# Context half of the second layer's latent attention, moved to the first stage of a two-layer transformer kernel

### What is the reference?

```python
h_ctx = modulate(rms_norm(ctx, norm1_g[layer]), m_ctx[0], m_ctx[1])
...
mc = mla_qkv(zc[4], zc[5], zc[6], mla_q_norm_g, mla_w_uq, mla_kv_norm_g, mla_w_ukv, None)
att_lat = mla_attention(ml[0], ml[1], jnp.concatenate([mc[2], ml[2]], axis=1),
                        jnp.concatenate([mc[3], ml[3]], axis=1), jnp.concatenate([mc[4], ml[4]], axis=1))

def mla_qkv(cq, ckv, kr, q_norm_g, w_uq, kv_norm_g, w_ukv, rope_fn):
    ...
    kv = (rms_norm(ckv, kv_norm_g) @ w_ukv).reshape(B, L, N_MLA_HEADS, MLA_QK_NOPE + MLA_V_DIM)
    k_nope, v = kv[..., :MLA_QK_NOPE], kv[..., MLA_QK_NOPE:]
    k_rope = kr[:, :, None, :]
    ...
```

### What does the change do?

The first stage gets two more weight units, `ck` and `ukv` of the second layer. The context rows are loaded behind the third unit, normalised and turned before the dilated loop; their latents, keys and values are computed between the heads of the loop and in the output projection, and are kept in SBUF until the mixer. The mixer computes these products for the token rows alone, its keys lie in two tiles, so the logits against them are made in two halves of 256 columns, and its ring has 4 slots: slots 2 and 3 hold `in_rows`, `rk_rows`, `ret` and the token keys. The load of the first layer norm's rows waits for the last head's logits, that of the second's for the router's. ScalarE and VectorE get the evacuations that belong to the new products.

```diff
-        rk_rows = B(9).rearrange("p (t d) -> p t d", t=TC)
+        rk_rows = ring[:, 3 * SLOT:3 * SLOT + BUF].rearrange("p (t d) -> p t d", t=TC)
...
-        in_rows = ring[:, 5 * SLOT:6 * SLOT].rearrange("p (j d) -> p j d", j=4)
+        in_rows = ring[:, 2 * SLOT:3 * SLOT].rearrange("p (j d) -> p j d", j=4)
...
-        ret = pool[:, 9 * BUF:11 * BUF].rearrange("p (t c) -> p t c", t=TC)
+        ret = ring[:, 3 * SLOT:4 * SLOT].rearrange("p (t c) -> p t c", t=TC)
...
-        knT = pool[:, 9 * BUF:11 * BUF].rearrange("p (h t) -> p h t", h=MH)
-        mv = [B(3).rearrange("p (j c) -> p j c", j=2), B(5).rearrange("p (j c) -> p j c", j=2)]
+        knT = [w.rearrange("p (h t) -> p h t", h=MH) for w in (B(9), ring[:, 2 * SLOT:2 * SLOT + BUF])]
+        mv = [w.rearrange("p (j c) -> p j c", j=2) for w in (B(10), B(3))]
...
+        unit_a("ck", cols(a["w_in_2"][0], OFF["ck"], CKR), 8, CKR)
         ada_units(2)
+        unit_a("ukv", cols(a["mla_w_ukv_2"][0], 0, 2048), 2, 2048)
...
-        PLACE = {"a": (0, 1, 2, 3, 4, 5), "m1": (2, 3, 4, 5, 0, 1), "b": (2, 3, 4, 0, 1), "m2": (5, 1, 2, 3, 4, 0)}
+        PLACE = {"a": (0, 1, 2, 3, 4, 5), "m1": (4, 5, 0, 1, 2, 3), "b": (4, 5, 0, 1), "m2": (3, 2, 5, 0, 1, 4)}
         BEFORE = {"a": {}, "m1": {j: ("a", len(units_a) - 6 + j) for j in range(SLOTS)},
-                  "b": {n: ("m1", j) for n, j in enumerate((0, 1, 2, 4, 5))},
-                  "m2": {j: ("b", len(units_b) - 6 + j) for j in range(1, SLOTS)}}
+                  "b": {n: ("m1", n) for n in range(4)},
+                  "m2": {0: ("rows", 0), 1: ("rows", 1), **{j: ("b", len(units_b) - 6 + j) for j in range(2, SLOTS)}}}
...
+            pe.wait_ge(*stage("ctxn_ready"))
+            transposes("cT", ctx_rows, 4, among=4)
             ada_round(1)
             sb_values(3)
-            in_values("v_dl")
...
+            def context_latent(t):
+                n = UA["ck"]
+                w = part("a", n, KC, CKR)
+                landed("a", n)
+                pe.wait_ge(S("ctxT_ready"), 8)
+                ps = open_tile(pe, ("ckc", t), bank=(6, 4)[t])
+                for k in range(KC):
+                    i = mm(ps[:, 0:CKR], ctxT[:, k, t * P:(t + 1) * P], w[:, k, :], start=(k == 0), stop=(k == KC - 1))
+                filled(i, ("ckc", t))
+                if t == 1:
+                    multiplied("a", n, ("ckc", 1))
+
+            def turn_context_latent():
+                pe.wait_ge(S("ckc_ready"), 2)
+                ps = open_tile(pe, "ckcT", bank=6)
+                for c in range(2):
+                    for t in range(TC):
+                        i = tp(ps[:, c * T + t * P:c * T + (t + 1) * P], ckn_c[:, t, c * P:(c + 1) * P], ident)
+                filled(i, "ckcT")
+
+            def context_keys(hp, bank):
+                n = UA["ukv"]
+                w = part("a", n, 2, 2048)
+                landed("a", n)
+                pe.wait_ge(S("cknTc_ready"), 2)
+                ps = open_tile(pe, ("knc", hp), bank=bank)
+                for e in range(2):
+                    f = (2 * hp + e) * (NOPE + MV)
+                    for k in range(2):
+                        i = mm(ps[:, e * T:(e + 1) * T], w[:, k, f:f + NOPE], cknT_c[:, k, :], start=(k == 0), stop=(k == 1))
+                filled(i, ("knc", hp))
+
+            def context_values(t, g, bank):
+                n = UA["ukv"]
+                w = part("a", n, 2, 2048)
+                ps = open_tile(pe, ("mvc", t, g), bank=bank)
+                for k in range(2):
+                    heads = w[:, k, :].rearrange("p (h f) -> p h f", h=MH)[:, 4 * g:4 * g + 4, NOPE:]
+                    i = mm(ps[:, :].rearrange("p (h f) -> p h f", h=4), cknT_c[:, k, t * P:(t + 1) * P], heads,
+                           start=(k == 0), stop=(k == 1))
+                filled(i, ("mvc", t, g))
+                if t == 1 and g == 1:
+                    multiplied("a", n, ("mvc", 1, 1))
...
+            n = UA["v_dl"]
+            by_rows([("v_dl", 0)], "a", n, part("a", n, KC, 512), [(xT, 0)], 512, among=4, last=False)
             dl_logits(0)
+            by_rows([("v_dl", 1)], "a", n, part("a", n, KC, 512), [(xT, 1)], 512, among=4)
+            context_latent(0)
             for h in range(HEADS + 1):
                 if h == 1:
                     ada_turn(1)
-                if h == 4:
+                    context_latent(1)
+                if h == 5:
+                    turn_context_latent()
                     ada_round(2)
+                if h == 6:
+                    context_keys(0, 6)
+                    context_keys(1, 4)
                 if h == 7:
                     ada_turn(2)
                     pe.wait_ge(*stage("y_sb_ready"))
                     transposes("yT", y_rows, 2, among=4)
+                    context_keys(2, 6)
+                if h == 8:
+                    context_keys(3, 4)
+                    context_values(0, 0, 6)
                 if h + 1 < HEADS:
                     dl_logits(h + 1)
                 if h < HEADS:
                     dl_turn(h)
+                if h == 1:
+                    pe.wait_ge(S("v_ready"), 4)
                 if h > 0:
                     dl_values(h - 1)
...
+            context_values(0, 1, 4)
+            context_values(1, 0, 6)
             pe.wait_ge(*stage("y_ready"))
-            transposes("yT", y_rows, 2, first=2, at=(4, 6))
+            transposes("yT", y_rows, 2, first=2, at=(5, 7))
+            context_values(1, 1, 4)
             pe.wait_ge(S("yT_ready"), 8)
             half_proj("wo1", "a", WOUT0, yT, 0, 1, (0, 1), range(4))
 
-            pe.wait_ge(*stage("ctxn_ready"))
-            transposes("cT", ctx_rows, 4, at=(4, 5, 6, 7))
...
-            by_rows([("ck", j) for j in range(4)], "b", n, part("b", n, KC, CKR), both, CKR)
+            by_rows([("ck", t) for t in range(TC)], "b", n, part("b", n, KC, CKR), [(latT, t) for t in range(TC)], CKR)
...
-            for h in range(MH):
-                ps = open_tile(pe, ("kn", h))
-                for k in range(2):
-                    f = h * (NOPE + MV)
-                    i = mm(ps[:, :], w[:, k, f:f + NOPE], cknT[:, k, :], start=(k == 0), stop=(k == 1))
-                filled(i, ("kn", h))
-            for j in range(4):
+            for hp in range(MH // 2):
+                ps = open_tile(pe, ("kn", hp))
+                for e in range(2):
+                    f = (2 * hp + e) * (NOPE + MV)
+                    for k in range(2):
+                        i = mm(ps[:, e * T:(e + 1) * T], w[:, k, f:f + NOPE], cknT[:, k, :], start=(k == 0), stop=(k == 1))
+                filled(i, ("kn", hp))
+            for t in range(TC):
                 for g in range(2):
-                    ps = open_tile(pe, ("mv", j, g))
+                    ps = open_tile(pe, ("mv", t, g))
                     for k in range(2):
                         heads = w[:, k, :].rearrange("p (h f) -> p h f", h=MH)[:, 4 * g:4 * g + 4, NOPE:]
-                        i = mm(ps[:, :].rearrange("p (h f) -> p h f", h=4), cknT[:, k, j * P:(j + 1) * P], heads,
+                        i = mm(ps[:, :].rearrange("p (h f) -> p h f", h=4), cknT[:, k, t * P:(t + 1) * P], heads,
                                start=(k == 0), stop=(k == 1))
-                    filled(i, ("mv", j, g))
-            multiplied("b", n, ("mv", 3, 1))
+                    filled(i, ("mv", t, g))
+            multiplied("b", n, ("mv", 1, 1))
...
                 for e in range(2):
-                    mm(ps[e][:, :], qnT[:, 2 * hp + e, t * P:(t + 1) * P], knT[:, 2 * hp + e, :], start=True, stop=False)
+                    half = slice(e * ROPE, (e + 1) * ROPE)
+                    mm(ps[e][:, :], qrT[half, hp, t * P:(t + 1) * P], krT[half, :], start=True, stop=False,
+                       skip_group_check=True)
                 for e in range(2):
-                    half = slice(e * ROPE, (e + 1) * ROPE)
-                    filled(mm(ps[e][:, :], qrT[half, hp, t * P:(t + 1) * P], krT[half, :], start=False, stop=True),
-                           ("s", 2 * p + e))
+                    for w in range(2):
+                        i = mm(ps[e][:, w * T:(w + 1) * T], qnT[:, 2 * hp + e, t * P:(t + 1) * P], knT[w][:, 2 * hp + e, :],
+                               start=False, stop=True, skip_group_check=True)
+                    filled(i, ("s", 2 * p + e))
...
+                    if phase == "a" and n == 2:
+                        sp.dma_start(ctx_rows, a["ctx_2"][0].rearrange("(t p) d -> p t d", p=P)).then_inc(S("ld_ctx"), 16)
...
+            for h in range(HEADS):
+                if h == 2:
+                    context_square(0)
+                    context_square(1)
+                if h == 6:
+                    context_turned()
+                    ada_out(2)
+                if h == 7:
+                    context_keys_out(0)
...
+            for hp in (2, 3):
+                context_keys_out(hp)
+            for t in range(TC):
+                for g in range(2):
```

(167 more changed lines are left out.)

37 lines of the change are left out of this document (11 added, 26 removed).

### What did one profiled run look like?

The page is one execution under the profiler, slowest core; times in us unless marked ns, Lnnn a source line. Parts: engine busy times, 40 slices in busy tenths (PEclk is TensorE's granted clock), DMA queues, the critical chain, the costliest instruction groups (busy, mean ns, idle before and its releaser), DMA issues.

```text
span 2273.2 us, 23094 instructions
## 1 busy us (share of the span) xinstructions
PE 2163.1 (95%) x9089; PEld 931.8 (41%) x9089; DVE 468.2 (21%) x1031; ACT 347.1 (15%) x521; POOL 34.2 (2%) x56
## 2 busy tenths in 40 slices
PE   8999899999998999999999999999999999999997
PEld 6755333222236465645445533333333333333332
DVE  0225211111113311001044322112222112221113
ACT  1411111111111032211023211111111111111111
POOL 2000000000000000000000000000000000000000
PEclk9978899999999999999999999999999999999999
DMA  9673699999996313233340479999999999999994
GB/s 364 259 309 154 255 429 428 429 429 428 429 428 253 116 70 111 88 111 132 115 165 8 157 293 429 428 427 429 427 419 429 427 422 426 429 422 426 428 422 200
DMA packets 78937, 713.18 MB, mean 314 GB/s; under 512 B 6091, under 2 KB 8384, under 8 KB 38544
## 3 DMA queue, kind: packets, MB, share of 16 engines
q1 hardware_dynamic: 76896, 707.20, 75.2%
q0 software_dynamic: 2000, 5.41, 0.7%
HBM read 711.53 MB, written 1.06 MB: 313 GB/s over the span
## 4 chain that ended last, share of the span: by engine, by line
PE 81%; DMA 13%; ACT 3%; DVE 2%; issue 1%; POOL 0%; ACTq 0%; POOLq 0%; DVEq 0%; SPq 0%
PE bank L733 20%; PE bank L723 17%; DMA ring<-in_w_up 12%; PE bank L426 10%; PE bank L455 4%; PE bank L703 3%; PE bank L740 3%; PE bank L715 3%; PE bank L503 3%; PE bank L442 2%; PE bank L924 2%; PE bank L935 2%; ACT pool L1384 2%; PE bank L414 1%; PE bank L708 1%; PE bank L522 1%
## 5 line engine op out<-in xcount | busy, mean ns | idle before, releaser
L723 PE MATMUL bank<-ring,pool 128*64 128x512 f32 x2560 | 591.3, 615 | 25.0 <-DMA ring<-in_w_up 22.2
L733 PE MATMUL bank<-ring,pool 128*64 128x512 f32 x2048 | 448.2, 595 | 0.0
L723 PEld LDWEIGHTS bank<-ring,pool 128*64 128x64 f32 x2560 | 181.6, 141 | 409.1 <-issue 364.3
L733 PEld LDWEIGHTS bank<-ring,pool 128*64 128x64 f32 x2048 | 144.4, 137 | 281.0 <-issue 280.9
L426 PE MATMUL bank<-ring,pool 128*128 128x512 f32 (+2 forms) x544 | 224.0, 573 | 3.8 <-DVE pool L2038 3.8
L426 PEld LDWEIGHTS bank<-ring,pool 128*128 128x128 f32 x544 | 104.1, 192 | 120.9 <-issue 107.5
L1265 ACT ACTIVATE pool<-bank 128x512 f32<-128x512 f32 (+1 forms) x122 | 71.2, 583 | 331.5 <-PE bank L426 71.3
L1988 DVE TENSOR_SCALAR pool<-bank 128x512 f32<-128x512 f32 x32 | 22.1, 692 | 391.2 <-PE bank L733 391.2
L740 PE MATMUL bank<-pool,junk 64*128 64x512 f32 x400 | 99.4, 615 | 1.4 <-ACT pool L1399 1.4
L1999 DVE COPY junk<-bank 128x256 f32<-128x256 f32 x48 | 20.4, 424 | 389.2 <-PE bank L754 389.2
L1399 ACT ACTIVATE pool<-bank 128x512 f32<-128x512 f32 x48 | 28.7, 597 | 468.8 <-PE bank L723 468.8
(11 more groups left out here) (356 smaller groups left out, 1525.6 us busy)
## 6 DMA issues: line engine op xcount, KB each, us to landing
ring<-in_exp_w_gu SPq DMA_DIRECT2D x128, 2048.0 KB, 13.7
ring<-in_exp_w_down SPq DMA_DIRECT2D x64, 2048.0 KB, 9.9
ring<-in_w_gate SPq DMA_DIRECT2D x32, 2048.0 KB, 23.6
ring<-in_w_up SPq DMA_DIRECT2D x32, 2048.0 KB, 25.6
ring<-in_w_down SPq DMA_DIRECT2D x32, 2048.0 KB, 21.4
ring<-in_w_in SPq DMA_DIRECT2D x22, 2048.0 KB, 8.6
ring<-in_ada_w SPq DMA_DIRECT2D x12, 2048.0 KB, 19.4
ring<-in_w_out SPq DMA_DIRECT2D x4, 2048.0 KB, 12.1
```

The lines of the kernel that those rows point to most:

```text
L723: i = mm(dst[half[f], :], chunks[kk], weights[j][:, k, f * 512:(f + 1) * 512], start=(kk == 0), stop=(kk == KC - 1))
L733: i = mm(dst[half[f], :], chunks[2 * j + k], weights[j][:, k, at:at + 512], start=False, stop=(j == 3 and k == 1))
```

### How long did it take before?

| | |
|---|---|
| time, median of 3 runs | 2266.67 us (2266.5 to 2276.07) |
| the profiled execution, time | 2275.35 us |
| its span | 2273.2 us |
| TensorE busy (PE) | 2163.1 us, 95% |
| VectorE busy (DVE) | 468.2 us, 21% |
| ScalarE busy (ACT) | 347.1 us, 15% |
| DMA, mean over the span | 314 GB/s, 713.18 MB |
| chain that ended last | PE 81%, DMA 13%, ACT 3%, DVE 2% |
| mean granted TensorE clock | 0.969 |

### What was predicted before the run?

TensorE was taken to set the pace. Terms: -22.5 (mixer) + 1 (logits) + 22.5 (first stage) - 3 (idle time) - 4 (clock) + 2 (new waits) = -4 us, so 2263 us, between 2250 and 2276.

### What happened to the run time?

Run time stayed within half a per cent, down by 0.41%.

| | before | after |
|---|---|---|
| median | 2275.82 us (13 runs, 2265.29 to 3241.4) | 2261.39 us (13 runs, 2258.39 to 2266.47) |
| ratio | | 0.9959, 95% interval 0.9944 to 0.9974 |
| profiled execution: time, span | 2275.35 us, 2273.2 us | 2261.25 us, 2259.2 us |
| mean granted clock | 0.969 | 0.975 |

The kernel became faster by 0.4%. The median of before needs a word, as its executions lie on two levels: of 23 timed beside the last two experiments, 12 had a mean granted clock of 0.968 to 0.970 and took 2274.9 to 2278.1 us, and 11 had 0.973 to 0.976 and took 2263.3 to 2268.3 us (median 2266.3). The profile of before shows the upper level. The changed kernel has one level (13 executions, clock 0.973 to 0.977). Against the lower level of before it wins 2266.3 - 2261.4 = 4.9 us, against the upper (median 2277.3 us) 15.9 us.

What follows compares the result with a forecast made beforehand.

Steps and rivals of the forecast that it cites:

- What the mixer gives: Second mixer: halved latent, key and value products take about 22.5 us of TensorE work off the end in full.
- 1 us for the logits in two halves: Mixer: allowance of 1 us for extra instructions, as the logits are cut into two halves of 256 columns.
- the first stage pays full price: First stage: the same 22.5 us of products return, as TensorE is hardly idle there and delays are not absorbed later.
- the sum: Whole kernel: -22.5 + 1 + 22.5 - 3 - 4 + 2 = -4 us, giving 2263 us.
- 3 us of filled waits: Dilated loop to output projection: new pieces fill perhaps 3 us of about 4.6 us of TensorE idle time.
- 2 us of new ones: First stage: new waits for roots and for evacuations by ScalarE and VectorE take back about 2 us.
- The feared stall of the loop: Dilated loop: stalling on the new norm, transposes and evacuations, moved products take up to 40 us; about 2280 us in all.
- 4 of the 12 us: Head of the dilated loop: low clock costs about 12 us; dense products between the heads win back 4 us.

Runs made afterwards that it cites:

- the last two experiments: Kernel before with only TensorE's wait for the evacuated values moved to head 1: 2264.37 us; changed kernel with the value product whole again: 2260.02 us.

### Why was the prediction right, and where its reasons were not?

**The outcome.** Forecast were 2263 us, no change beyond 0.5%; measured were 2261.39 us and a ratio of 0.9959. The main cause of the measured gain is not that products were moved from one stage to another. It is that TensorE no longer stops for 0.99 us ahead of the first head's logits. Moving that one wait in the kernel before, with nothing else changed, took it from a median of 2274.9 us to 2264.4 us, and none of 12 executions had the low mean clock (0.969 or 0.970) that 12 of 23 executions of the kernel before had. The complete change, at 2261.4 us, is 3.0 us better than this one line by the medians and 2.1 us by the means; the two ranges overlap (2258.4 to 2266.5 us against 2260.7 to 2266.1).

**What the mixer gives: right.** Forecast were 22.5 us less, minus 1 us for the logits in two halves. The traces show 23.9 us between the end of the first expert layer and the branch projection behind the latent attention; 22.3 us are the halved products, and the attention loop with its logits in halves did not get longer but 1.1 us shorter.

**That the first stage pays full price: right, and more so than the sum had it.** The sum had 22.5 us of products, less 3 us of filled waits, plus 2 us of new ones: 21.5 us. Between two executions that both had the full clock in the loop, the kernel with only the wait moved begins its first expert block at 225.6 us and the changed kernel at 249.3 us, 23.7 us later for 22.5 us of products. The filled waits (1.74 and 1.89 us before the last values and in the projection, 0.17 us now) are eaten by new ones: 1.39 us ahead of the value product, where the wait for the evacuated keys now stands, and 2.22 us in the turn of the rows ahead of the router; and the first half of the value product ran in part at half clock (8.78 us instead of 7.10). Leaving out 7.5 us of the latents gave 7.9 us back. With 14.4 us of latents, keys and values left out, 13.5 us came back between the value product and the first expert block. The feared stall of the loop on the new chain of norm, transposes and evacuations did not come: TensorE was busy 24.00 of 24, 10.00 of 10 and 20.00 of 20 us. The transfer as such thus moves about 23.7 us against 23.9 us, which is nothing; that the medians (2261.4 against 2264.4 us) leave it 3 us is not explained by this.

**The clock: the step that failed.** The prediction said that dense products between the heads would bring the clock back earlier and counted 4 of the 12 us, since the pieces that fall into the slow stretch would run slowly themselves. In the changed kernel there was no slow stretch for them to fall into, and it was not the dense products that kept it away: the kernel before with its value product split around the first head's logits and the wait behind it moved, without any context product in the loop, had the clock at 1.00, and so had the changed kernel with its latents cut to an eighth. The whole stretch is gone, worth 12 us (24 us at half clock) in the executions that had it and nothing in the others. Dense work can end a low stretch: with products on constants added to the kernel before, and the stop left in, the clock was 0.57 at 131 to 134 us and 1.00 from 134 us, and all 7 executions had a mean clock of 0.975 to 0.977. So the size of this term was wrong even for the mechanism it named: dense work would have been worth most of the 12 us, not 4. But in the changed kernel the stop is gone as well, and with the latents cut the clock stayed full without them. No run has the changed kernel with the stop left in. The prediction counted the 0.99 us as idle time to be filled, worth 0.99 us; it went with a loss of about 11 us in half of the executions (medians 2277.3 and 2266.3 us of the two levels).

**That one profile stands for the kernel: also missed.** The profile before (span 2273.2 us, clock 0.969) showed the upper of two levels, while the median of the first three executions, 2266.67 us, was on the lower one; the median of 13 is 2275.82 us. The forecast of 4 us off 2266.67 us mixed the two: it took a clock gain from a profile that this median did not contain. Against the lower level the gain is 4.9 us; that the forecast of 4 us met it is partly luck, since 4 us of clock were credited that the lower level can't give, 2.4 us of gain in the mixer were not foreseen, and the 2.2 us that the first stage cost beyond the sum happened to cancel them. It is luck too that the ratio of 0.9959 fell within 0.5%: it depends on how many executions of before are on the upper level.

**The clock gate.** In the trace the granted clock of the kernel before goes from 1.00 to 0.50, that is from 2.4 to 1.2 GHz, at about 133 us: behind a dense product, 0.99 us of standstill and the first light products of two heads. It stays there through the light heads until the dense modulation round, and is back at 1.00 at about 157 us. The Trainium skill, page "TensorE: Matmul & The Clock Gate", Part 1 (The HAM clock gate), tells of these two levels, and says that being throttled is the default and that activity releases it; the trace agrees, with 0.50 and 1.00 and the rise in the dense round. The same part says that the monitor runs freely and isn't restarted with a kernel, so that the same kernel can meet it in another phase in each run. This would fit the two levels of before (clock 0.969 or 0.975 with one program); no run here shows the monitor itself. The section "Why this matters for your kernels" of the same page warns of gaps between bursts that are longer than the one here. By it alone a stop of 0.99 us would be harmless. The runs say otherwise: with this stop ahead of the light work, half of the executions had the low mean clock, and with the wait moved none of 12.

### What carries over to other kernels?

Look at what TensorE does at the seam between dense and light work, and move waits to the first use of what they guard: a stop of 1 us in front of a light stretch can cost ten. Compare windows of two profiles by the work in them and not by the time at which they lie: a window fixed in time takes in other work once the program is shorter. When work is moved out of a stage where TensorE is always busy into another such stage, expect a sum of zero, and undo the small reorderings that came with the move one at a time before crediting the move. Take several executions with their granted clock before a difference is read: a median over two levels that lie 11 us apart says little about a change worth 3 us.

### What did the runs show of the hardware?

One program can have two times by its clock alone. The profiled execution of the kernel before spent 24 us at half clock in the head of the dilated loop. By their mean clock (0.969 or 0.970) 12 of 23 executions were like it, and the others (0.973 to 0.976) were 11 us faster; none of these others was profiled.

A short stop need not do much harm. The changed kernel stops for 1.39 us ahead of its value product, and in its profile the clock falls for the dense product behind it (0.57 from 116 to 120 us, the product takes 8.78 us), where the kernel before with the value product split around the first head's logits has the same stop and runs the product in 7.10 us. Behind that stop comes dense work, and the clock is back by 120 us, so it costs 1.7 us and not 11. A stop of 0.64 us between two light heads did no harm in the kernel with the split.

A stop is not needed for a fall either. In the kernel with only the wait moved TensorE was busy 13.00 of 13 us from 185 to 198 us, at clock 1.00, and the clock was 0.50 from 198.5 to 222 us. What TensorE did last before that was a dense product until about 194.5 us and then 4 us of small ones, the last of them with 16 columns; its next stop came only at 210 us:

```profile
187.59 7.03 PE L455 MATMUL bank<-ring,pool 128*128 128x512 f32 x16
194.46 1.04 PE L466 MATMUL bank<-cst,pool 128*128 128x128 f32 x8
195.43 1.03 PE L620 MATMUL bank<-pool 64*128 64x512 bf16 x4
196.40 1.96 PE L602 MATMUL bank<-rw,pool 128*128 128x16 f32 x16
198.20 3.37 PE L611 MATMUL bank<-misc,cst 128*128 128x16 f32 x16
...
216.62 0.21 PE L770 MATMUL bank<-cst,pool 128*16 128x1 f32 x2 [6.29 <-DVE pool L1874]
```

The heads of the loop, in the same kernel, ran for 14.0 us at clock 1.00. What sets the two apart, and why a given execution of the kernel before falls on one side or the other, stays open.
